# Third token sum moved beside the first pair, the layer boundary reordered, output tiles loaded earlier, and low parts of two operands by a product with minus the unit matrix in both layers

### Which function is being tuned?

```python
def reference(x, mem, w_in_a, sink_a, w_in_b, w_in_c, rpb_c, w_mkv, w_out, ln_g, ln_b):
    for i in range(DEPTH):                      # DEPTH = 2
        q, k, v, mq, gate = split_proj(jnp.einsum('bld,de->ble', x, w_in[i]), SPLIT)
        o_mix = mixer(q, k, v, ...)             # layer 0: band attention with sinks; layer 1: three dilations
        mk, mv = split(jnp.einsum('bmd,de->bme', mem, w_mkv[i]), 2)
        o_mem = memory_attention(mq, mk, mv)
        y = concatenate([o_mix, o_mem]) * silu(gate)
        branch = jnp.einsum('ble,ed->bld', y, w_out[i])
        x = layer_norm(ALPHA * x + branch, ln_g[i], ln_b[i])
    return x
```

### Which lines change?

1. Memory projection: the low parts of B11 (j = 0) and B21 (j = 5) of layer 0 are made by TensorE (`less_high`) and ScalarE (`x_low` of ScalarE) instead of VectorE. That is eight more matmuls of 512 columns. A second copy of minus the unit matrix lies in the operand slot of j = 4.
2. T3 of layer 0 and its two parts (four times a sum, a high part and a low part) are made at steps 8 and 9 of the first pair instead of in stages 20 to 23 of the memory projection.
3. The first product of layer 0 no longer waits for the last copies of the memory projection; the second one does.
4. Boundary: the transposes of layer 1 come in another order; those of B11's fourth part and B12's first two parts, and two of the products with minus the unit matrix, now come ahead of the last of the eight banks of the output projection. The first T1 is made ahead of the last shift of the layer normalization. T2 and T4 wait for the transpose, no longer for the high part.
5. The first four tiles of the output projection are loaded four steps earlier, and the first of them is split three steps earlier.

```diff
+        X_ORDER = ([(B11, i) for i in range(4)] + [(B12, 0), (B12, 1), (B12, 2), (B22, 0), (B12, 3)]
+                   + [(B22, i) for i in range(1, 4)] + [(B21, i) for i in range(4)])
...
+        LEFT = (0, 5)
...
-            if 20 <= n < 24:
-                return [(2, 3)] * (n == 20) + [(4, n - 20)]
+            return [(2, 3)] if n == 20 else []
+
+        def left_during(n):
+
+            if 4 <= n <= 20 and n % 4 < 2:
+                return [(0, (n - 4) // 4)] if n % 4 == 1 else [(5, n // 4 - 2)] if n > 4 else []
             return []
...
-                    if T == products(layer) - 11:
+                    if T == products(layer) - 15:
                         sp.wait_ge(*product_done(FIRST_PAIR[layer] + PAIRS[layer] - 1, 1))
                         for q in range(Y_RAW):
                             load_y(layer, q)
...
+            def less_high(layer, j, i):
                 block_ = {0: B11, 3: B22, 5: B21}[j]
                 if j == 0:
-                    pe.wait_ge(b11_done, 4 + i + 1)
-                else:
-                    pe.wait_ge({3: t2_done, 5: t4_done}[j], 4 + i + 1)
-                pe.wait_ge(op_hi[j], 4 + i + 1)
-                nc.tensor.matmul(x_columns(1, block_, i), minus, operand(j, 0, i), start=False,
-                                 stop=True, skip_group_check=True).then_inc(op_less[j], 1)
+                    pe.wait_ge(b11_done, 4 * layer + i + 1)
+                pe.wait_ge(minus_done, layer + 1)
+                pe.wait_ge(op_hi[j], 4 * layer + i + 1)
+                nc.tensor.matmul(x_columns(layer, block_, i), minus[layer], operand(j, 0, i),
+                                 start=False, stop=True, skip_group_check=True).then_inc(op_less[j], 1)
...
-                    if j == 0 and layer == 0:
-                        pe.wait_ge(mk_free, 2 * DEPTH * MEM_HEADS)
+                    if j < 2 and layer == 0:
+                        pe.wait_ge(mk_free, 2 * DEPTH * MEM_HEADS - 1 + j)
+                    if j == 1 and layer == 0:
                         pe.wait_ge(mv_free, DEPTH * MEM_HEADS)
...
                             if layer == 1 and T == 4:
-                                for block_, i in ((B12, 2), (B12, 3), (B22, 0), (B22, 1)):
+                                for block_, i in X_ORDER[6:12]:
                                     x_group(1, block_, i)
                             product_begins(g, j)
-                        if layer == 1 and T in (4, 5):
-                            x_group(1, B22, T - 2)
...
+                    for j, i in left_during(n):
+                        less_high(0, j, i)
                     if 4 <= n < 20:
                         x_group(0, n % 4, (n - 4) // 4)
...
-                        if layer == 0 and h == 1:
-                            if t == 1:
-                                x_group(1, B11, 0)
-                                x_group(1, B11, 1)
-                            if t == 2:
-                                x_group(1, B11, 2)
-                                less_high(0, 0)
-                                less_high(0, 1)
-                            if t == 3:
-                                x_group(1, B11, 3)
-                                less_high(0, 2)
-                                x_group(1, B12, 0)
-                                x_group(1, B12, 1)
-                                less_high(0, 3)
+                            if layer == 0 and h == 1:
+                                operands_between(2 * t + c)
+            def operands_between(b):
+                if b == 3:
+                    x_group(1, B11, 0)
+                    x_group(1, B11, 1)
+                if b == 5:
+                    x_group(1, B11, 2)
+                    less_high(1, 0, 0)
+                    less_high(1, 0, 1)
+                    x_group(1, B11, 3)
+                if b == 6:
+                    x_group(1, B12, 0)
+                    x_group(1, B12, 1)
+                    less_high(1, 0, 2)
+                    less_high(1, 0, 3)
...
-                for j, i in ((3, 0), (3, 1), (2, 0), (3, 2), (2, 1), (3, 3), (2, 2), (2, 3)):
-                    x_high(1, j, i)
+                for j in (2, 3):
+                    for i in range(4):
+                        x_high(1, j, i)
...
             def second_token_sum(layer, i):
-                dve.wait_ge(op_hi[3], 4 * layer + i + 1)
+                dve.wait_ge(xt_ready, x_number(layer, B22, i) + 1)
...
             def fourth_token_sum(layer, i):
-                dve.wait_ge(op_hi[5], 4 * layer + i + 1)
+                dve.wait_ge(xt_ready, x_number(layer, B21, i) + 1)
...
                 if layer == 0:
-                    for i in range(4) if T == 5 else ():
-                        x_low(0, 6, i)
+                    for i in range(4) if T == 8 else ():
+                        third_token_sum(0, i)
+                    for i in range(4) if T in (5, 9) else ():
+                        x_low(0, 6 if T == 5 else 4, i)
                     return
                 if T == 0:
-                    for i in range(4):
+                    for i in range(1, 4):
                         first_token_sum(1, i)
...
-                    if 20 <= n < 24:
-                        third_token_sum(0, n - 20)
                     for j, i in x_during(n):
-                        x_low(0, j, i)
+                        if j not in LEFT:
+                            x_low(0, j, i)
...
                     scale(t)
+                if layer == 0:
+                    first_token_sum(1, 0)
                 for half in HALVES if layer == 1 else (slice(0, D),):
                     shift(7, half, ln_done_v)
```

More of the change, by code:

```diff
@@ L209, in encoder @@
         Y_SLOTS = 2 + len(LATE)
-        minus = xs[:, 6, 0, KH - 1, HALF - P:]
+        minus = (xs[:, 4, 0, KH - 1, HALF - P:], xs[:, 6, 0, KH - 1, HALF - P:])
         y_split = x_ops[:, 2 * XW:2 * XW + 1024 * Y_SLOTS].rearrange("p (s a n) -> p s a n",
@@ L330, in encoder @@
         op_hi = [sem(f"op_hi{j}") for j in range(X_OPS)]
+        minus_done = sem("minus_done")
         op_less = {j: sem(f"op_less{j}") for j in (0, 3, 5)}
@@ L741, in x_number @@
                 return 4 + 4 * i + block_
-            return 4 + X_GROUPS + 4 * block_ + i
+            return 4 + X_GROUPS + X_ORDER.index((block_, i))
         def x_source(block_, i):
@@ L751, in group_done, with mem_bank @@
             return (op_lo[0], t1_done, op_lo[3], op_lo[5])[block_], 4 * layer + i + 1
+        def mem_bank(i):
+            return XB[0][i][:, :].rearrange("p (k n) -> p k n", k=KH)
         def x_columns(layer, block_, i):
-            return x_bank(x_number(layer, block_, i))[:, :].rearrange("p (k n) -> p k n", k=KH)
+            return XB[layer][block_ if layer == 0 else i][:, :].rearrange("p (k n) -> p k n", k=KH)
         def operand(j, a, i):
@@ L765, in operand_source @@
                 block_ = {0: B11, 3: B22, 5: B21}[j]
-                return x_columns(layer, block_, i), (xt_ready, x_number(layer, block_, i) + 1)
+                done = {0: (xt_ready, x_number(layer, block_, i) + 1), 3: (t2_done, n), 5: (t4_done, n)}
+                return x_columns(layer, block_, i), done[j]
             return {1: (t1_cols[:, i], (t1_done, n)), 2: (t2_cols[:, i], (t2_done, n)),
                     4: (b11_cols[:, i], (t3_done, n)), 6: (t1_cols[:, i], (t4_done, n))}[j]
+        LEFT = (0, 5)
         def x_during(n):
@@ L773, in x_during @@
             if 4 <= n < 20:
-                return {B11: [(0, i)], B12: [(2, i - 1)] if i > 0 else [], B22: [(3, i), (1, i)],
+                return {B11: [(0, i)], B12: [(2, i - 1)] if i > 0 else [], B22: [(1, i), (3, i)],
                         B21: [(5, i)]}[block_]
-            if 20 <= n < 24:
-                return [(2, 3)] * (n == 20) + [(4, n - 20)]
+            return [(2, 3)] if n == 20 else []
+        def left_during(n):
+            if 4 <= n <= 20 and n % 4 < 2:
+                return [(0, (n - 4) // 4)] if n % 4 == 1 else [(5, n // 4 - 2)] if n > 4 else []
             return []
@@ L842, in y_slot @@
             return 2 + LATE.index(e) if e in LATE else EARLY.index(e) % 2
-        def x_bank(number):
-            return XB[0 if number < 4 + X_GROUPS else 1][number % BANKS_X]
         loads_behind = {}
@@ L1141, in _, with rows_to_columns @@
         def _(pe):
-            def rows_to_columns(number, source):
+            def rows_to_columns(columns, source):
                 for k in range(4):
-                    mm = nc.tensor.matmul(x_bank(number)[:, k * P:(k + 1) * P],
+                    mm = nc.tensor.matmul(columns[:, k, :],
                                           source[:, k * P:(k + 1) * P], ident[:, :], start=(k == 0),
@@ L1158, in x_group @@
                 if layer == 1 and block_ == B11:
-                    pe.wait_ge(consts, 3)
                     pe.wait_ge(z_free, 8 + BRANCH_BANKS.index(2 + i) + 1)
-                rows_to_columns(x_number(layer, block_, i), x_source(block_, i))
```

(56 more changed lines are left out.)

### What does the profiler show before the change?

One profiled execution on the slowest core, in us unless ns is written; L12 is line 12 of the kernel. 1 busy time (PEld: TensorE's weight loads), 2 busy tenths in 40 slices (PEclk: granted clock), 3 DMA queues, 4 the chain that ended last, 5 costly groups with the idle time before them and its releaser, 6 DMA issues.

```text
span 2131.8 us, 31603 instructions
## 1 busy us (share of the span) xinstructions
PE 2094.2 (98%) x10796; PEld 1758.5 (82%) x10796; DVE 1600.7 (75%) x3662; ACT 1076.7 (51%) x2646; POOL 18.4 (1%) x23
## 2 busy tenths in 40 slices
PE   8899999999999998999999999999999999999998
PEld 8788888888888887888888888888888888888887
DVE  6777877777665458868888888888888888777465
ACT  6445444545554234455555555555555565665321
POOL 0000000000000001000000000000000000000001
PEclk9999999999999999999999999999999999999999
DMA  8311111111127461213233133133233232325642
GB/s 267 109 45 36 50 60 50 60 60 51 45 83 233 149 199 55 75 50 97 76 84 95 57 97 98 51 109 86 65 110 83 67 100 81 105 50 183 223 158 94
DMA packets 242458, 204.99 MB, mean 96 GB/s; under 512 B 20852, under 2 KB 198076, under 8 KB 242300
## 3 DMA queue, kind: packets, MB, share of 16 engines
q1 hardware_dynamic: 242300, 202.97, 31.7%
HBM read 168.40 MB, written 34.52 MB: 95 GB/s over the span
## 4 chain that ended last, share of the span: by engine, by line
PE 76%; DVE 13%; DMA 5%; issue 3%; ACT 2%; SPq 1%; DVEq 0%; POOLq 0%; POOL 0%; ACTq 0%
PE bank L1177 14%; PE bank L1179 14%; PE bank L1178 14%; PE bank L1255 7%; PE bank L1227 7%; PE bank L1354 5%; PE bank L1355 5%; PE bank L1356 5%; DVE work L1679 5%; PE bank L1241 4%; DVE ring L1679 2%; DMA work<-weight_scratch 2%; DMA weight_scratch<-trig 1%; DVE work L1810 1%; DMA v_scratch<-work 1%
## 5 line engine op out<-in xcount | busy, mean ns | idle before, releaser
L1177 PE MATMUL bank<-x_ops,ring 128*128 128x512 f32 (+1 forms) x1808 | 843.2, 466 | 8.3 <-DVE ring L1679 3.4
L1179 PE MATMUL bank<-x_ops,ring 128*128 128x512 f32 (+1 forms) x1808 | 698.1, 386 | 0.0
L1178 PE MATMUL bank<-x_ops,ring 128*128 128x512 f32 (+1 forms) x1808 | 696.1, 385 | 0.0
L1679 DVE SCALAR_TENSOR_TENSOR ring<-raw,ring 128x512 fp32r<-128x512 f32 x368 | 251.2, 685 | 218.2 <-ACT ring L1404 218.0
L1179 PEld LDWEIGHTS bank<-x_ops,ring 128*128 128x128 f32 x1808 | 340.7, 188 | 70.9
L1177 PEld LDWEIGHTS bank<-x_ops,ring 128*128 128x128 f32 x1808 | 345.2, 191 | 53.6 <-issue 6.3
L1501 ACT COPY work<-bank 128x256 f32<-128x256 f32 (+2 forms) x448 | 164.1, 366 | 430.1 <-PE bank L1241 429.2
L1178 PEld LDWEIGHTS bank<-x_ops,ring 128*128 128x128 f32 x1808 | 345.0, 191 | 37.2
L1404 ACT CAST ring<-raw 128x512 fp32r<-128x512 f32 x368 | 226.9, 618 | 167.0 <-PE bank L1356 147.0
L1255 PEld LDWEIGHTS bank<-work 128*128 128x128 f32 x1744 | 262.2, 190 | 44.3 <-ACT work L1501 4.0
L1518 ACT ACTIVATE work<-work,soft 128x256 f32<-128x256 f32 (+2 forms) x448 | 226.7, 506 | 135.5 <-DVE soft L1858 133.9
(11 more groups left out here) (86 smaller groups left out, 2174.0 us busy)
## 6 DMA issues: line engine op xcount, KB each, us to landing
raw<-in_w_in_b SPq DMA_DIRECT2D x160, 256.0 KB, 3.2
raw<-in_w_out SPq DMA_DIRECT2D x112, 256.0 KB, 3.5
raw<-in_w_in_a SPq DMA_DIRECT2D x80, 256.0 KB, 3.1
work<-weight_scratch SPq DMA_DIRECT2D x24, 768.0 KB, 5.2
y_scratch<-work SPq DMA_DIRECT2D x32, 512.0 KB, 2.9
x_ops<-y_scratch SPq DMA_DIRECT2D x64, 256.0 KB, 4.8
work<-v_scratch SPq DMA_DIRECT2D x48, 256.0 KB, 4.5
raw<-in_w_mkv SPq DMA_DIRECT2D x32, 256.0 KB, 5.1
```

Source lines behind the costliest of these rows:

```text
L1177: nc.tensor.matmul(dst, w_h, x_h, start=start, stop=False, skip_group_check=again)
L1178: nc.tensor.matmul(dst, w_h, x_l, start=False, stop=False, skip_group_check=again)
L1179: return nc.tensor.matmul(dst, w_l, x_h, start=False, stop=stop, skip_group_check=again)
L1679: return nc.vector.scalar_tensor_tensor(out=dst, in0=a, scalar=1.0, in1=b, op0=ALU.mult, op1=op)
```

### How long did it take before?

| | before |
|---|---|
| time, median of 3 runs | 2135.83 us (2134.71 to 2136.05) |
| profiled execution's own time | 2133.57 us |
| its span | 2131.8 us |
| TensorE matmul (PE) busy | 2094.2 us, 98% |
| VectorE (DVE) busy | 1600.7 us, 75% |
| ScalarE (ACT) busy | 1076.7 us, 51% |
| mean granted clock of TensorE | 0.998 |

### What happened to the run time?

The edit hardly moved the run time (+0.15%).

The changed kernel takes 2138.18 us (median of 20 runs), the kernel before 2135.18 us (median of 20 runs beside them). The ratio is 1.0015 with a 95% interval from 1.0009 to 1.0022: slower by about 3.2 us by the ratio (the medians differ by 3.0), where 4.3 us faster was forecast. One execution out of the 20, of 12080.72 us, is left out of the ratio.

A forecast was written before the change was run, and what follows sets the result against it. TensorE was taken to bound the kernel, its matmuls busy for 98% of the span. Gains of 2.5 (memory projection), 1.3 (output projection) and 0.5 us (boundary) sum to 4.3 us, giving 2131.5 us, range 2127.5 to 2136.

The forecast's parts named there:

- The price of the eight products: Memory projection: eight more TensorE matmuls of 512 columns cost about 2.0 us, as three such matmuls start within 0.76 us.
- Most of the 5.4 us should go, say 4.5.: Memory projection: relieving VectorE of sixteen operations and freeing the first product removes about 4.5 us of TensorE's 5.4 us idle.
- The strongest way to a slower kernel: TensorE waits at each new product, later normalization costs 2 us, nothing won back: about 2139.8 us; chance of slower 0.06.
- should cost nothing: Layer 0's first pair: T3 moves to steps with idle time on VectorE, at no cost.
- The output tiles: Output projection of layer 0: an earlier load and split should remove 1.29 us of TensorE's waiting.
- The boundary: Between the layers: waits of 2.52 us (T1) and 1.73 us (T2) move more than they shrink; about 0.5 us won.

### Why was the prediction wrong?

**Main cause.** The change took two burdens off VectorE in the memory projection: T3, and the low parts of B11 and B21, which TensorE and ScalarE made instead by eight products with minus the unit matrix. The second, with the order between ScalarE and VectorE that came with it, is what made the kernel slower. With those low parts given back to VectorE, and that order as before, but all else kept, the kernel ran at 0.9972 of the time before instead of 1.0015, some 9 us faster. The memory projection took 63.74 us instead of 71.43 (69.25 before). Of these 7.69 us, 1.2 lie ahead of the first of the eight products and are not theirs: the changed kernel's first matmuls follow one another 0.21 us apart instead of 0.12, the pace of the lower of TensorE's two clock levels. In the other 6.5 us, the eight products cost 0.31 us each, 2.5 us, and the rest is TensorE's waiting, 5.1 us ahead of the four products for B21 against 1.1 us of all waits in this stage without them: 2.5 + 5.1 - 1.1 = 6.5.

**The price of the eight products** is the step that failed. The sum set 2.0 us for them, eight times their pitch, and nothing for what they would wait for. Their own time was 2.5 us, not far off. The waits ahead of four of them, 5.1 us, were the missing term. A product that TensorE executes in the middle of a stage waits for VectorE's T4 and ScalarE's high part of this very round, with about one stage of room; the weights are split three stages ahead. In the changed kernel one such product waited 2.30 us, and three 0.9 us each. These waits can also cost more than their length, since the clock can fall behind them: it did in three of the five traces that have the eight products (mean granted clock 0.76 to 0.77 over the 7.2 us with the first wait).

**"Most of the 5.4 us should go, say 4.5."** These 5.4 us are TensorE's idle time late in the memory projection. It was VectorE's backlog, as read from the windows before, and all three waits that make up the 5.4 us went. But the sum took the sixteen operations as one relief. Without the eight products the three waits are gone as well, and the memory projection is 5.5 us shorter than before, although VectorE still has no idle time from 28.7 to 50.4 us. So T3's move (eight of the operations) and letting the first product of layer 0 go ahead of the memory projection's last copies were enough; with T3 alone put back into the changed kernel's stage, a wait of 2.88 us late in the stage came back, and none at the first product did. The other eight operations bought nothing that these two had not, and brought waits. As the products' waits took the place of the old ones, TensorE's idle time behind the first product of the stage fell by 1.1 us (6.2 to 5.1), not by 4.5.

**"The strongest way to a slower kernel", that TensorE waits for ScalarE and VectorE at each of the eight new products.** This happened at four of the eight. The rival named 2139.8 us, and 2138.18 were measured; that the two are so near is in part luck, since half of the rival's loss was 2 us at the boundary, and with the old boundary put back the kernel took 1.0008 (0.9999 to 1.0016) of the time before, which cannot be told from the changed kernel's 1.0015. The measured ratio of 1.0015 lies in the band within 0.2%, which had a chance of 0.46, and the time lies above the upper end of the range, 2136 us.

**The order between ScalarE and VectorE** was in the diff and not in the prediction: the high parts of B22 and B21 now waited for VectorE's T2 and T4. ScalarE stood 9.1 us at eight high parts for it. With the old order alone put back the ratio was 1.0000, so by the ratios it is worth about 3 us of the 9, an uncertain share; TensorE still waited 3.9 us, now for T4 directly. Putting the four products one stage later instead, with the new order kept, left ScalarE waiting 11.3 us and the kernel at 1.0010. The Trainium skill's page "PSUM — Partial Sum Buffer", section "PSUM bank collisions raise a hardware error", says that two engines must not access one bank in the same partitions at the same time, reads included; by that the high part of B21 and T4, which read one bank, have to come one after the other in either kernel. No run here shows such a collision.

**T3 "should cost nothing" in its new place.** It costs 1.5 us there: layer 0 takes 572.9 us with T3 in the first pair and 571.4 with it in the memory projection, and TensorE waits 1.28 us for T3's low parts. It is worth that: with T3 back in the memory projection and the products kept, that stage took 4.5 us longer and the kernel ran at 1.0030.

**The output tiles**, loaded and split earlier, were right: 1.29 us forecast, and the wait of 1.45 us in the timeline is gone. **The boundary** was right in kind, that its waits move more than they shrink. The 0.5 us forecast cannot be told from none: six traces with the new order have 209.17 to 210.93 us there, two with the old one 209.00 and 210.64.

By the ratios, the boundary and the output tiles together are worth 1.9 us (0.9991 with the memory projection put back), T3's move and the lifted wait 4.1 us more (0.9972), and the low parts on TensorE, with the order that came with them, cost 9.2 us (1.0015). These are differences between successive kernels, so that they sum to the 3.2 us by construction. The traces bear out the middle one: with T3 moved and the first product's wait lifted, the memory projection takes 63.74 us instead of 69.51, and layer 0 takes 572.91 instead of 571.46.

### What carries over to other kernels?

When several operations are taken off a busy engine at once, ask of each whether the backlog still reaches the engine that sets the time without it: in the fastest kernel here VectorE was full from 28.7 to 50.4 us, and TensorE waited for 1.1 us in the whole stage. Before a small operation is moved to the engine that sets the time, count what it waits for and how many stages of room it has; here four waits of 0.9 to 2.3 us cost more (5.1 us) than the eight operations themselves (2.5 us), and one more stage of room brought the waits down to 3.8 us only. And when the order of two helper engines is turned around, follow what else stands behind it in the waiting engine's program.

### What did the runs show of the hardware?

One wait of some 2 us on TensorE can cost more than its length, and does not always. In the run with the old order, the window with a wait of 2.33 us has a mean granted clock of 0.76, a mix of the two levels of 2.4 and 1.2 GHz:

```profile
28.70:35.90 7.20, 5.29 (x30) 5.07 (x31) 3.82 (x8) 4.92 (x12) 0.00 (x0) 0.76 0.98 237
```

In the changed kernel's trace the same window, with a wait of 2.30 us, has 1.00. The length of the wait alone does not decide it: with the old boundary put back a wait of 3.16 us at the same place left 0.77 in this window, and with T3 put back a wait of 3.17 us left 1.00. And the same instructions of layer 1, from its first pair to its output projection, took between 1087.56 and 1095.79 us in eight traces; TensorE's waits for VectorE's work on the tile `soft` are 0.7 us there in one trace and 5.1 in another, and what sets these was not looked into.
